# A gated NSA and differential-attention block on eight cores: gate units moved into the key stage, NSA attention moved behind the value product, PX in fp32, a ring of up to 16 slots

**Profiler page.** How to read it: one execution, slowest core, us unless ns; L and a number is a source line. 1 busy time by engine, 2 the same in 40 slices (tenths; PEclk the granted TensorE clock), 3 DMA queues, 4 the chain that set the end, 5 groups by cost and what they waited for, 6 DMA issues and landing times.

```text
span 909.9 us, 8214 instructions; the slowest of 8 cores (905.2 to 909.9 us)
## 1 busy us (share of the span) xinstructions
PE 736.0 (81%) x3576; PEld 357.7 (39%) x3576; DVE 137.1 (15%) x244; ACT 139.1 (15%) x226; POOL 7.1 (1%) x16
## 2 busy tenths in 40 slices
PE   6999999999999999998766666766666666766775
PEld 5766767755556456553111111111111111112432
DVE  2435132212221333211100200000000000000001
ACT  2372111232122333210000100000000000000000
POOL 1000001000000000000000000000000000000000
PEclk7999999999999999999999999999999999999999
DMA  8995657876777998899999999999999999999995
GB/s 254 342 332 189 241 183 240 269 249 227 259 265 248 321 341 298 289 320 347 347 339 335 342 348 333 340 344 345 334 344 338 348 330 345 344 344 338 340 343 201
DMA packets 39699, 278.29 MB, mean 306 GB/s; under 512 B 4643, under 2 KB 4643, under 8 KB 7152
## 3 DMA queue, kind: packets, MB, share of 16 engines
q1 hardware_dynamic: 38592, 273.76, 88.0%
q0 software_dynamic: 1072, 4.01, 1.7%
HBM read 277.17 MB, written 0.58 MB: 305 GB/s over the span
## 4 chain that ended last, share of the span: by engine, by line
DMA 52%; PE 45%; ACT 2%; DVE 1%; issue 0%; SPq 0%; DVEq 0%
DMA raw<-in_stream 52%; PE acc L543 13%; PE ob L609 13%; PE misc L738 5%; PE acc L586 2%; PE ob L555 2%; PE ob L598 2%; PE acc L568 2%; PE acc L725 1%; PE acc L808 1%; PE acc L776 1%; ACT x_nat L896 1%; PE tw L696 1%; PE acc L750 0%; PE acc L794 0%
## 5 line engine op out<-in xcount | busy, mean ns | idle before, releaser
L609 PE MATMUL ob<-raw,xg 128*64 128x512 f32 x704 | 174.0, 611 | 90.3 <-DMA raw<-in_stream 90.2
L609 PEld LDWEIGHTS ob<-raw,xg 128*64 128x64 f32 x704 | 41.9, 136 | 213.8 <-DMA raw<-in_stream 167.4
L609 PE MATMUL ob<-raw,fu 128*64 128x256 f32 (+1 forms) x528 | 88.5, 467 | 41.1 <-DMA raw<-in_stream 40.9
L609 PE MATMUL ob<-raw,own_f 128*64 128x512 f32 x384 | 95.0, 605 | 0.0
L609 PEld LDWEIGHTS ob<-raw,fu 128*64 128x64 f32 x528 | 33.6, 137 | 94.3 <-DMA raw<-in_stream 72.4
L543 PE MATMUL acc<-h_hi,w_lo 128*128 128x512 f32 x128 | 52.2, 407 | 7.7 <-DVE h_lo L1093 7.7
L1086 DVE TENSOR_TENSOR w_lo<-raw,w_hi 128x1024 fp32r<-128x1024 f32 x32 | 38.8, 1222 | 87.2 <-ACT w_hi L885 87.2
L543 PE MATMUL acc<-h_lo,w_hi 128*128 128x512 f32 x128 | 51.2, 400 | 0.0
L543 PE MATMUL acc<-h_hi,w_hi 128*128 128x512 f32 x128 | 51.1, 400 | 0.0
L885 ACT ACTIVATE w_hi<-raw 128x1024 fp32r<-128x1024 f32 x32 | 33.3, 1053 | 94.8 <-PE acc L543 78.0
L609 PE MATMUL ob<-raw,mixed 128*64 128x512 f32 x128 | 31.4, 606 | 16.9 <-DMA raw<-in_stream 16.9
(11 more groups left out here) (188 smaller groups left out, 641.4 us busy)
## 6 DMA issues: line engine op xcount, KB each, us to landing
raw<-in_stream SPq DMA_DIRECT2D x248, 1024.0 KB, 31.2
raw<-in_stream SPq DMA_DIRECT2D x8, 512.0 KB, 27.0
x_nat<-in_x_rows SPq DMA_DIRECT2D x2, 2048.0 KB, 38.6
x_t<-in_x_turned SPq DMA_DIRECT2D x3, 1024.0 KB, 21.4
bias<-bias_d POOLq DMA_DIRECT2D x4, 512.0 KB, 17.4
own_nat<-in_own_rows POOLq DMA_DIRECT2D x1, 1024.0 KB, 12.0
x_t<-in_x_turned SPq DMA_DIRECT2D x2, 256.0 KB, 9.8
x_t<-in_x_turned SPq DMA_DIRECT2D x1, 512.0 KB, 11.6
```

Source lines behind the costliest of these rows:

```text
L609: t = mm(ob[OWN_NO[b] % 2][side * OWN:(side + 1) * OWN, 0:n], left[:, kt, :], w[:, c:c + n], start=kt == 0, stop=kt == TILES_OF.get(b[0], ...
```

**Old kernel.**

| | us |
|---|---|
| median of 3 runs | 917.52 |
| lowest and highest | 917.05, 974.46 |
| the profiled execution | 911.65 |
| its slowest core, first to last instruction (the span) | 909.9 |
| the other cores | 905.2 to 909.2 |
| TensorE busy | 736.0 |
| VectorE, ScalarE, GpSimd busy | 137.1, 139.1, 7.1 |
| HBM read in the span | 277.17 MB |

**Task.**

```python
h = rms_norm(x, norm_mix_g); proj = h @ w_in            # split in twelve parts
k_cmp, v_cmp = compress_blocks(kc), compress_blocks(vc) # gelu(blocks @ w1) @ w2, 32 blocks
o_nsa = nsa_mixer(...)      # 8 heads, 2 groups: compressed, selected and window attention,
                            # each times its own sigmoid gate
a = softmax(q1 k1 + bias) - lam * softmax(q2 k2 + bias) # 4 differential heads
o_d = rms_norm(a @ v_d, diff_head_g) * (1 - lam_init)
g_a, g_b = split(sigmoid(g_m))                          # g_m has 2 x 2048 columns
x = x + (g_a * (o_nsa @ w_up_nsa) + g_b * (o_d @ w_up_diff)) @ w_out
a, b = split(rms_norm(x) @ w_ff_in); x = x + (silu(a) * b) @ w_ff_out
return rms_norm(x, norm_final_g)
```

**Modification.** The order of the stream changes: the 9 units of the key stage have 32 own units between them (Q 1, W1, G 0 and G 1), the KT units have Q 0 and G 2, then come G 3 and PX mixed, then VD, UD, UN, O. KT begins with unit 44 and ends with unit 67; VD begins with unit 80 as before; UD and UN change places. PX becomes one fp32 product in place of three fp32r products, so `a_hi`, `a_lo` and the splitting of PX go. The d_fold steps come earlier, `px_turn` and `y` directly behind each PX unit. The NSA tiles start with VD, one for every three halves, with the normalisation of the differential heads among them. All 32 gate tiles are stored raw, and four sigmoids follow the last. The ring grows from 6 slots to 8, 13, 14 and 16 at four events. The probabilities of the differential heads are kept in the bias tile, and several tiles get another place in memory.

```diff
-GATES_RAW = 2
+GATES = 4
 STREAM = ([("C", 0, 3)]
-          + mixed_stream([("C", 0, 1), ("K", 0, 4), ("V", 0, 4)], [("Q", 1, 8), ("W1", 0, 4), ("W1", 1, 4)])
-          + mixed_stream([("KT", d, 2) for d in range(DH)], [("Q", 0, 8), ("G", 0, 8)])
-          + [("G", 1, 8), ("G", 2, 4), ("PX", 0, 1), ("G", 2, 2), ("PX", 1, 1), ("G", 2, 2), ("PX", 2, 1), ("G", 3, 2), ("PX", 3, 1)]
-          + [("G", 3, 6), ("VD", 0, 4), ("VD", 1, 4), ("UN", 0, 4), ("UN", 1, 4), ("UD", 0, 4), ("UD", 1, 4), ("O", 0, 8), ("O", 1, 8)]
+          + mixed_stream([("C", 0, 1), ("K", 0, 4), ("V", 0, 4)], [("Q", 1, 8), ("W1", 0, 4), ("W1", 1, 4), ("G", 0, 8), ("G", 1, 8)])
+          + mixed_stream([("KT", d, 2) for d in range(DH)], [("Q", 0, 8), ("G", 2, 8)])
+          + [("G", 3, 4)] + [piece for n in range(4) for piece in (("PX", n, 1), ("G", 3, 1))]
+          + [("VD", 0, 4), ("VD", 1, 4), ("UD", 0, 4), ("UD", 1, 4), ("UN", 0, 4), ("UN", 1, 4), ("O", 0, 8), ("O", 1, 8)]
...
-GROWN = KV_END // 2 + RAW + 1
+V_END = LAST["V", 0]
+GROWTH = {"split": (V_END // 2 + RAW + 1, 2), "keys": (KV_END // 2 + RAW + 3, 5), "rows": (KV_END // 2 + RAW + 8, 1),
+          "values": (LAST["VD", 1] // 2 + RAW + 9, 2)}
...
-    slots = []
+    slots, free = [], list(range(RAW))
     for u in range(UNITS):
...
+        slots.append(GROWN[u][1] if u in GROWN else free.pop(0))
+        free.append(slots[u])
...
-            h = max(e + 4, nsa_at(TILES - 1) + 10)
-            put(pe, h - 1, "px_turn", n)
-            put(dve, h, "y", n)
+            put(pe, e + 2, "px_turn", n)
+            put(dve, e + 3, "y", n)
...
-        h = KV_END + (7 if d == DH - 1 else 3 + d)
+        h = KV_END + (2, 2, 3, 7)[d]
         put(pe, h, "d_fold", d)
-        put(act, h + 1, "a_hi", d)
-        put(dve, h + 1, "a_lo", d)
+        put(act, h, "a", d)
+    for n in range(GATES):
+        put(act, LAST["G", GATES - 1] + 4, "sigmoid", n)
+    for m in range(DH // 2):
+        e = LAST["VD", m]
+        put(act, e + 3, "d_square", m)
+        put(pe, e + 4, "d_sum", m)
+        put(dve, e + 4, "d_ms", m)
+        put(act, e + 4, "d_rstd", m)
+        put(dve, e + 4, "d_norm", m)
     for u in range(TILES):
-        h = nsa_at(u)
+        h = FIRST["VD", 0] + 1 + 3 * u
         put(pe, h, "scores", u)
-        put(dve, h + 1, "scores", u)
-        put(act, h + 2, "exp", u)
-        put(dve, h + 3, "scale", u)
-        put(pe, h + 4, "transposes", u)
-        put(act, h + 5, "transposes", u)
-        put(pe, h + 7, "values", u)
+        put(dve, h, "scores", u)
+        put(act, h, "exp", u)
+        put(dve, h + 1, "scale", u)
+        put(pe, h + 2, "transposes", u)
+        put(act, h + 2, "transposes", u)
+        put(pe, h + 4, "values", u)
         if u % 2 == 1:
-            put(act, h + 8, "o", u // 2)
+            put(act, h + 4, "o", u // 2)
...
-                if GROWN <= u < GROWN + MORE:
-                    sp.wait_ge(d_scores_done, DH)
+                if u in GROWN:
+                    event = GROWN[u][0]
+                    if event == "split":
+                        sp.wait_ge(half_done, V_END + 1)
+                    elif event == "keys":
+                        sp.wait_ge(d_scores_done, DH)
+                    elif event == "rows":
+                        sp.wait_ge(a_done, DH)
+                    else:
+                        sp.wait_ge(half_done, LAST["VD", 1] + 1)
...
-                        for step, (left, w) in enumerate(((a_hi, w_lo), (a_lo, w_hi), (a_hi, w_hi))):
-                            t = mm(acc[two][:, :], left[:, kt, rows], w[i][:, a * COLS:(a + 1) * COLS],
-                                   start=kt == 0 and step == 0, stop=kt == NT - 1 and step == 2)
+                        t = mm(acc[two][:, :], a_t[:, kt, rows], w[:, a * COLS:(a + 1) * COLS], start=kt == 0, stop=kt == NT - 1)
...
-                if b[1] == 0 and part == 0:
-                    pe.wait_ge(y_ready, 8)
+                if part % 2 == 0:
+                    pe.wait_ge(y_ready, part + b[1] + 1)
...
-                A(sides(sig, tiles8(n)), turned(4), ACT.Copy if n < GATES_RAW else ACT.Sigmoid).then_inc(turn_used, 1)
+                A(sides(sig, tiles8(n)), turned(4), ACT.Copy).then_inc(turn_used, 1)
```

More of the change, by code:

```diff
@@ L92 @@
 UNITS = HALVES // 2
-SPLIT = [half for half, (b, _part) in enumerate(HALF_OF) if b[0] in ("C", "K", "V", "PX")]
+SPLIT = [half for half, (b, _part) in enumerate(HALF_OF) if b[0] in ("C", "K", "V")]
 SPLIT_NO = {half: n for n, half in enumerate(SPLIT)}
@@ L106 @@
 KV_END = LAST["KT", DH - 1]
-GROWN = KV_END // 2 + RAW + 1
+V_END = LAST["V", 0]
+GROWTH = {"split": (V_END // 2 + RAW + 1, 2), "keys": (KV_END // 2 + RAW + 3, 5), "rows": (KV_END // 2 + RAW + 8, 1),
+          "values": (LAST["VD", 1] // 2 + RAW + 9, 2)}
+SLOTS = RAW + sum(n for _u, n in GROWTH.values())
+GROWN = {}
+for _name, (_u, _n) in GROWTH.items():
+    for _i in range(_n):
+        GROWN[_u + _i] = (_name, RAW + len(GROWN))
 def slot_table():
-    slots = []
+    slots, free = [], list(range(RAW))
     for u in range(UNITS):
-        if GROWN <= u < GROWN + MORE:
-            slots.append(RAW + u - GROWN)
-        else:
-            slots.append(u % RAW if u < GROWN else slots[u - RAW - MORE])
+        slots.append(GROWN[u][1] if u in GROWN else free.pop(0))
+        free.append(slots[u])
     return slots
@@ L205, in schedule @@
     for d in range(DH):
-        h = KV_END + (7 if d == DH - 1 else 3 + d)
+        h = KV_END + (2, 2, 3, 7)[d]
         put(pe, h, "d_fold", d)
-        put(act, h + 1, "a_hi", d)
-        put(dve, h + 1, "a_lo", d)
+        put(act, h, "a", d)
[8 more added lines that the diff above has]
+        put(dve, e + 4, "d_norm", m)
     for u in range(TILES):
-        h = nsa_at(u)
+        h = FIRST["VD", 0] + 1 + 3 * u
         put(pe, h, "scores", u)
-        put(dve, h + 1, "scores", u)
-        put(act, h + 2, "exp", u)
-        put(dve, h + 3, "scale", u)
-        put(pe, h + 4, "transposes", u)
-        put(act, h + 5, "transposes", u)
-        put(pe, h + 7, "values", u)
-        if u % 2 == 1:
-            put(act, h + 8, "o", u // 2)
[L221 to L231, removed]
+        put(dve, h, "scores", u)
[4 more added lines that the diff above has]
+        put(pe, h + 4, "values", u)
+        if u % 2 == 1:
+            put(act, h + 4, "o", u // 2)
+    assert h + 4 < FIRST["UN", 0]
     e = LAST["O", 1]
@@ L282, in build @@
         pt = [at(f"pt{n}", [P, NT, P], R_H + 40 * KB + 2 * KB * n) for n in range(2)]
[L283 to L298, removed]
+        px = [at(f"px{n}", [P, COLS], R_H + 44 * KB + 2 * KB * n) for n in range(2)]
+        y = at("y", [P, KT, DH, OWN], R_H + 48 * KB)
+        od = at("od", [P, 2 * DH, OWN], R_H + 44 * KB)
+        od_sq = at("od_sq", [P, 2 * DH, OWN], R_H + 46 * KB)
+        d_rstd = at("d_rstd", [P, DH, OWN], R_H + 27 * KB)
+        sums = at("sums", [P, 2, OWN], R_H + 37 * KB)
+        end_rstd = at("end_rstd", [P, OWN], R_H + 38 * KB)
+        sq = at("sq", [P, KT, OWN], R_H + 40 * KB)
+        homes = ([R_RING + 8 * KB * n for n in range(RAW + 2)] + [R_H + 8 * KB * n for n in range(3)]
+                 + [R_KV + 32 * KB, R_KV + 40 * KB, R_KV + 24 * KB, R_H + 48 * KB, R_H + 56 * KB])
+        raw = [at(f"raw{n}", [P, UNIT], homes[n]) for n in range(SLOTS)]
         w_hi = [at(f"w_hi{n}", [P, HALF], R_RING + 48 * KB + 4 * KB * n, F32R) for n in range(HL)]
@@ L315, in build @@
         x2 = at("x2", [P, KT, OWN], R_KV + 12 * KB)
[L316 removed]
+        xg = at("xg", [P, KT, OWN], R_KV + 16 * KB)
+        mixed = at("mixed", [P, KT, OWN], R_KV + 20 * KB)
         own_f = at("own_f", [P, KT, OWN], R_OWN)
@@ L329, in build @@
         cbias = at("cbias", [NC_, NH, OWN], MISC + 13 * KB)
-        zd = [at(f"zd{d}", [P, S], MISC + (15, 17, 9, 11)[d] * KB) for d in range(DH)]
+        zd = [at(f"zd{n}", [P, S], MISC + (15 + 2 * n) * KB) for n in range(2)]
         top = [MISC + 19 * KB]
@@ L382, in sem @@
             return ctx.enter_context(nc.semaphore(name))
-        w_landed = [sem(f"w_landed{n}") for n in range(RAW + MORE)]
+        w_landed = [sem(f"w_landed{n}") for n in range(SLOTS)]
         hi_ready, lo_ready, half_done = sem("hi_ready"), sem("lo_ready"), sem("half_done")
@@ L570, in keys_of_heads, with rows_of_x @@
                 return t
-            def rows_of_x(b, i, part):
+            def rows_of_x(b, w, part):
                 n = b[1]
@@ L747, in d_fold_step @@
                 if d >= 2:
-                    pe.wait_ge(a_lo_ready, d - 1)
+                    pe.wait_ge(a_ready, d - 1)
                 for kt in range(NT):
-                    t = mm(acc[2 + d % 2][:, kt * OWN:(kt + 1) * OWN], zd[d][:, kt * P:(kt + 1) * P], fold[:, :], start=True, stop=True)
+                    t = mm(acc[2 + d % 2][:, kt * OWN:(kt + 1) * OWN], bias[:, PAIRS + d, kt * P:(kt + 1) * P], fold[:, :],
+                           start=True, stop=True)
                 t.then_inc(a_done, 1)
@@ L851, in _ @@
```

(5 more changed lines are left out.)

77 lines of the change are left out of this document (34 added, 43 removed).

**After the run.** Run time went down by 2.8%.

The changed kernel takes 890.94 us (median of 5 runs, lowest 889.77); the kernel before takes 917.52 beside it. The ratio is 0.9716 with a 95% interval of 0.9695 to 0.9738, or 26.1 us less. The forecast was 891.8 us with a range of 881 to 908. In some executions of every kernel the cores of one die or of both show a lower granted clock and the time is some per cent longer (954.67 us in one of these 5); the ratios leave such executions out. The profiled execution took 889.77 us with a span of 887.9 on its slowest core; rows of "after" are of that core.

What follows compares the result with a forecast made beforehand. TensorE bounds the kernel up to 390.8 us, DMA from 426.3. VD at 370.1 plus 60.0 puts unit 94 at 430.1 and unit 109's landing at 436.8, not 462.55: -25.7 us off 917.52, 891.8 us, range 881 to 908.

Steps and rivals of the forecast that it cites:

- The frame: Whole kernel: everything behind unit 109 stays the same, so the time changes as that unit's landing does, by -25.7 us.
- KT and VD: Starts of two stages on TensorE: KT should begin near 219 us, VD (unit 80) at 370.1 in place of 390.8.
- Rival D: Key stage: six slots can't feed five units for a gap, TensorE waits 2 us in 8 gaps; 908 us, chance 0.04.
- the spare of 3.1 us for each gap: Key stage: between key units TensorE takes 18.4 us while DMA needs 15.3 us for five units.
- charge of 1 us for the bias tiles: Key stage: bias loads take 9 us of DMA, mostly covered; 1 us charged, with 0 and 6 as ends.
- the sum: Landing of unit 109: issued at 430.1 us, 5.7 us to land, 1 us for the bias: 436.8.
- PX: Ahead of VD: a PX unit in fp32 takes 7.2 us in place of 5.56, +6.6 us over four.
- Units 80 to 93: VD to the end of attention: 55.8 us of work and 4.2 of waits, 60.0 us in all.
- Rival A: Units 80 to 93: softmax chains lie bare, the stretch takes 86 us or more; 934.6 us, slower, chance 0.04.
- The rule on table loads: Attention behind VD: a skill page's drain of 1.38 us at six table changes costs at most 8.3 us, change -17.4.
- The two bounds of unit 109: Its landing: TensorE allows 436.8 us, DMA alone 426.4, so TensorE is the later by 10 us.
- rival C: Units 80 to 93 have no waits, PX is at 0.88, DMA alone decides, 426.4: -36, 881 us, chance 0.10.

Runs made afterwards that it cites:

- e9: The kernel before with PX alone changed, to one fp32 product in place of three fp32r products: 919.2 us, ratio 1.0072 to the kernel before.
- e4: The changed kernel with PX split and in three fp32r products again, the ring shallower until PX is done: 887.87 us, ratio 0.9703 to the kernel before.
- e3: The changed kernel with the four transposes behind G 3 (unit 81) done 17 times in place of once: +4.0 us against the changed kernel.
- e12: The changed kernel with the four transposes behind G 3 (unit 81) done 33 times in place of once: +14.7 us against the changed kernel.
- e6: The changed kernel with the four transposes behind UN 0 (unit 101) done 17 times in place of once: 886.3 us, ratio 0.9697 to the kernel before.
- e7: The changed kernel with half of the PX products left out, so its output differs: 879.67 us, 7.8 us less than the changed kernel.
- e8: The changed kernel with the NSA tiles begun two halves later and ended at unit 95: 890.97 and 892.22 us in the two comparable executions, no interval.

**Why the prediction was right.**

**The frame held.** It was that the end is the landing of unit 109 plus a stretch that no edit changes. The landing went from 462.5 to 435.7 on the slowest cores, -26.8 against -25.7, and by -25.8 in the mean of the cores; the last column of the table shows the constant stretch. The median moved by 26.6. The profiled execution alone fits less well: it came out at 889.77 and not at 885.9, because of the 433 us behind unit 109 that its second trace does not have.

**KT and VD.** KT began at 219.6 (219), unit 80 at 368.55 (370.1). Rival D fell: the spare of 3.1 us for each gap was real, and TensorE did not wait 2 us in each of 8 gaps. It did wait for `raw` in the key stage by way of the split, once and for 1.6 us (1.1 in the mean of the cores). The prediction names such a wait as a sign of being wrong; here it is the size of its own charge of 1 us for the bias tiles, and falls in the time in which they load. Unit 109 was issued at 428.5 and landed 7.2 us later, where the sum had 430.1, 5.7 (the least of the rows) and that 1 us. The way of the unit was 1.5 us too short, and the issue, with the charge in it, 2.6 too late. The errors cancel to 1.1 us, and that they do so is luck.

**PX.** 7.0 us for a unit against 7.2, so +5.8 and not +6.6 over four. That the edit costs time by itself is shown by e9 (+6.6 us). In the changed kernel it costs nothing that e4 could measure; by the two bounds, undoing it moves TensorE's down by 1.3 us and DMA's up to 435.8, so that nothing is won.

**Units 80 to 93.** 59.8 us against 60.0, with 2.1 of idle time against 4.2, and so 57.7 of work against 55.8: the work was 1.9 too low and the waits 2.1 too high. The sum was closer than its parts, which again is luck. Rival A asked for 86 us.

**The rule on table loads.** The rows behind the first scaling decide it. In the changed kernel:

```profile
373.92 0.58 ACT L987 ACTIVATE sig<-tw 128x512 f32<-128x512 f32 x1
...
374.52 1.28 ACT L1021 ACT_TABLE_LOAD   x1
...
375.81 2.19 ACT L1021 ACTIVATE sig<-sig 128x512 f32<-128x512 f32 x4
...
378.06 0.57 ACT L1005 ACTIVATE pt<-acc 128x512 f32<-128x512 f32 x1
...
378.65 1.28 ACT L993 ACT_TABLE_LOAD   x1
...
379.95 0.72 ACT L993 ACTIVATE p<-z,m 128x512 f32<-128x512 f32 x1
```

The load begins 0.02 us behind the end of the last activation, and the next activation 0.01 and 0.02 us behind the end of the load. The Trainium skill (ScalarE: Activation LUTs, What ACT_TABLE_LOAD costs) puts a drain of about 1.38 us on top of the load; the trace agrees with its 1.28 us for the load, and at these two switches there is no room for a drain. The measurement decides.

**The two bounds of unit 109.** TensorE sets it (e3, e12, e6), and DMA alone stands 7 us behind (e7: 434.5 to 427.4) where I had 10. The 3 us are three small errors: 3.13 us for a unit in that stretch and not 3.05, unit 76 at 324.0 and not 325.7, and a TensorE bound 2 us earlier as the mean of the cores than on the slowest one. This also sizes rival C, where DMA alone decides: e7's ratio on 917.52 is 883.8 us, and the forecast for C was 881.

**What brought the gain.** Undone one at a time, the ring gives back 13 us, the gates 12; PX nothing. The parts add up to the 26 us by chance only, since each shifts the other's bound. No run puts attention back ahead of the value product with the rest as it is, so what its new place gives or costs by itself is not shown. TensorE itself begins unit 94 at 427.0, 9.6 us later than before (417.4), and still the kernel is faster. The change trades 10 us of TensorE for a stream that is 26 us ahead.

**What to carry to other kernels.**

Where a kernel is TensorE-bound first and DMA-bound after, find the hand-over, the last unit that lands a bare latency behind its issue: in this kernel only what is ahead of it counted, and it counted one to one. There a slot more in the ring was worth one unit of stream time, and slots that came while another bound was later were worth nothing. Fill the DMA holes beside heavy products with units that are cheap for TensorE, and price each edit at both bounds before adding their gains.

**What the runs showed of the hardware that was not expected.**

- In e8, after 3.3 us without work on TensorE, the granted clock was 0.50 for some 6 us (380 to 386) on the slowest core, and a step of 1.12 us took 2.08. Seven of the eight cores lost the clock behind this wait and one kept it; four lost it behind a wait of 2.1 us. After the wait of 0.8 us in the changed kernel the clock stayed at 1.00 on every core. The Trainium skill (TensorE: Matmul & The Clock Gate, What's actually happening) describes this halving as a gate on recent activity; the trace agrees in that every fall stands behind idle time.
- 68 transposes of 128 by 128 in a run take 7.64 us, 0.11 each, where four alone take 0.66, 0.16 each (from the first start to the last end).
- With all eight cores reading, a core gets 339 GB/s over 395 us and a unit takes 3.09 us there, with TensorE busy for 263 us of them. In e7 a unit takes 3.13 from 324 to 427, with TensorE busy for 57.9 of 60 us.
